# A decoder trunk on one core: order of weights and first tile in the K projection, first loads of the q,k and attention phases in parts, one modulation chunk fetched among the weights

## The diff under test

Four parts. In projection `k` only the first four weight pieces (bank 0) are split ahead of tile 0; the other eight come after tile 0's own split, on ScalarE and on VectorE. In the q,k phase the first 512 columns of rows are fetched, copied and subtracted in four parts, each with its semaphore, and the first product waits part by part. In attention the first four blocks of q, k and v are fetched by themselves, ahead of the rest and ahead of part of the constants, and the first two groups wait for them alone. In `vo` the modulation's chunk pair 0 is fetched inside the stream of weight pieces. The fetch of the next projection's first four pieces moves from right behind the weights into tile 1's step.

```diff
--- before.py
+++ after.py
@@ -340,6 +340,7 @@
         NP = KD // WK
         wk_in = [ph.sem(f"wk_in{g}") for g in range(NP)]
         h_in, hi_ready, lo_ready = ph.sem("h_in"), ph.sem("hi_ready"), ph.sem("lo_ready")
+        first_hi, first_lo, first_in = ph.sem("first_hi"), ph.sem("first_lo"), [ph.sem(f"first_in{g}") for g in range(NP)]
         w_dram = d["a_w_in"][0].rearrange("(p k) n -> p k n", k=KD)
 
         def macros(eng, step):
@@ -385,13 +386,14 @@
                     for k in range(KD):
                         if pieces is not None and k % WK == 0:
                             pe.wait_ge(wlo_ready, pieces + k // WK + 1)
+                            pe.wait_ge(first_lo, k // WK + 1)
                         for n, (a, b) in enumerate(((0, 0), (0, 1), (1, 0))):
                             ins = nc.tensor.matmul(out_bank, ws[:, b, k, cols], hT[:, j, a, k, :], start=(k == 0 and n == 0), stop=(k == KD - 1 and n == 2))
                     return ins
 
                 def step(m, j):
-                    pe.wait_ge(hi_ready, m + 1)
-                    pe.wait_ge(lo_ready, m + 1)
+                    wait_from(pe, hi_ready, m)
+                    wait_from(pe, lo_ready, m)
                     for h in range(2 * AH):
                         if h < AH:
                             wait_from(pe, k_ev, AH * (m - 1) + h + 1)
@@ -407,20 +409,28 @@
             def _(act):
 
 
+                def first_rows_hi(g):
+                    act.wait_ge(first_in[g], 16)
+                    rows = slice(g * WK, (g + 1) * WK)
+                    nc.scalar.activation(hT[:, 0, 0, rows, :], full[:, rows, :], ACT.Copy).then_inc(first_hi, 1)
+
                 def rows_hi(m, j):
-                    act.wait_ge(h_in, 16 * m + 16)
+                    act.wait_ge(h_in, 16 * m)
                     wait_from(act, g_done, m - 1)
                     nc.scalar.activation(hT[:, j, 0, :, :], full[:, :, :], ACT.Copy).then_inc(hi_ready, 1)
 
                 def load(m):
                     act.dma_start(full[:, :, :], d["hT"][:, :, ds(m * MACRO, MACRO)].rearrange("k p t -> p k t")).then_inc(h_in, 16)
 
-                load(0)
+                for g in range(NP):
+                    act.dma_start(full[:, g * WK:(g + 1) * WK, :], d["hT"][g * WK:(g + 1) * WK, :, 0:MACRO].rearrange("k p t -> p k t")).then_inc(first_in[g], 16)
                 for g in range(NP):
                     fw.wait(act, g, 4)
                     rows = slice(g * WK, (g + 1) * WK)
                     nc.scalar.activation(ws[:, 0, rows, 0:QK], fw.w[:, g, :, :], ACT.Copy).then_inc(whi_ready, 1)
-                rows_hi(0, 0)
+                    if g:
+                        first_rows_hi(g - 1)
+                first_rows_hi(NP - 1)
                 for g in range(NP):
                     act.wait_ge(wk_in[g], 32)
                     rows = slice(g * WK, (g + 1) * WK)
@@ -428,7 +438,10 @@
 
                 def step(m, j):
                     if not (isinstance(m, int) and m == NM - 1):
-                        act.wait_ge(lo_ready, m + 1)
+                        if isinstance(m, int) and m == 0:
+                            act.wait_ge(first_lo, NP)
+                        else:
+                            act.wait_ge(lo_ready, m)
                         settle(act, waited)
                         load(m + 1)
                         rows_hi(m + 1, 1 - j)
@@ -448,15 +461,18 @@
                     for g in range(NP):
                         dve.wait_ge(whi_ready, before + g + 1)
                         rows = slice(g * WK, (g + 1) * WK)
-                        raw = wst[:, rows, :] if before else fw.w[:, g, :, :]
-                        nc.vector.tensor_tensor(ws[:, 1, rows, cut], raw, ws[:, 0, rows, cut], ALU.subtract).then_inc(wlo_ready, 1)
+                        nc.vector.tensor_tensor(ws[:, 1, rows, cut], wst[:, rows, :], ws[:, 0, rows, cut], ALU.subtract).then_inc(wlo_ready, 1)
 
                 def rows_lo(m, j):
-                    dve.wait_ge(hi_ready, m + 1)
+                    dve.wait_ge(hi_ready, m)
                     nc.vector.tensor_tensor(hT[:, j, 1, :, :], full[:, :, :], hT[:, j, 0, :, :], ALU.subtract).then_inc(lo_ready, 1)
 
-                weights_lo(slice(0, QK), 0)
-                rows_lo(0, 0)
+                for g in range(NP):
+                    rows = slice(g * WK, (g + 1) * WK)
+                    dve.wait_ge(whi_ready, g + 1)
+                    nc.vector.tensor_tensor(ws[:, 1, rows, 0:QK], fw.w[:, g, :, :], ws[:, 0, rows, 0:QK], ALU.subtract).then_inc(wlo_ready, 1)
+                    dve.wait_ge(first_hi, g + 1)
+                    nc.vector.tensor_tensor(hT[:, 0, 1, rows, :], full[:, rows, :], hT[:, 0, 0, rows, :], ALU.subtract).then_inc(first_lo, 1)
                 weights_lo(slice(QK, WC), NP)
                 dve.wait_ge(b_in, 16)
 
@@ -2110,7 +2126,7 @@
         full_st, ones_ready = ph.sem("full_st"), ph.sem("ones_ready")
         w_rows = w_dram.rearrange("(p k) n -> p k n", k=KD)
         NC_IN = 1 + roped_out + 2 * modulated
-        FIRST = {"vo": KD // WK, "k": KD // WK * NBK, "v": 2, "q": 2}[which]
+        FIRST = {"vo": KD // WK, "k": KD // WK, "v": 2, "q": 2}[which]
         pieces = [(slice(k, k + WK), slice(g * CH, (g + 1) * CH)) for g in range(NBK) for k in range(0, KD, WK)]
         NPF, use = fw.NPF, {"vo": 0, "k": 5, "v": 8, "q": 11}[which]
         following = {"vo": (lambda: d["a_w_in"][0], 0), "k": (lambda: d["b_w_kv"], QW), "v": (lambda: d["b_w_q"][0], 0), "q": None}[which]
@@ -2185,7 +2201,10 @@
                             sp.dma_start(raw(n), w_rows[:, rows, col0 + cut.start:col0 + cut.stop]).then_inc(fw.w_in[n % NPF], 16)
                         if first_layer and n == 2 * NPF:
                             store_rows(0, 0)
-                    if following:
+                            lm.sync_stages(sp)[0][0](0, 0)
+
+                def next_weights(c, j):
+                    if following and isinstance(c, int) and c == 1:
                         sp.wait_ge(wlo_ready, len(pieces))
                         fw.load(sp, following[0](), following[1])
 
@@ -2199,10 +2218,11 @@
                     weights()
                     stages = [(lambda c, j: None if isinstance(c, int) and c < 2 else load(c, j), 3)]
                 if lm:
-                    stages += lm.sync_stages(sp)[:1]
+                    lm_load, lm_lead = lm.sync_stages(sp)[0]
+                    stages += [(later_tiles(lm_load) if first_layer else lm_load, lm_lead)]
                 if first_layer:
                     stages += [(lambda c, j: None if isinstance(c, int) and c == 0 else store_rows(c, j), 1)]
-                skewed(sp, stages + ([(store_rows, 1)] if fused else []) + [(store_roped, -1) if roped_out else (store, 0)] + (lm.sync_stages(sp)[1:] if lm else []))
+                skewed(sp, stages + ([(store_rows, 1)] if fused else []) + [(store_roped, -1) if roped_out else (store, 0)] + (lm.sync_stages(sp)[1:] if lm else []) + [(next_weights, 0)])
                 if fused:
                     cb.sync_end(sp)
                 if lm:
@@ -2318,7 +2338,7 @@
                             act.wait_ge(ones_ready, 1)
 
                 if fused:
-                    skewed(act, [(later_tiles(transposed), 1), (later_tiles(whole_rows), 1), (first_tile(transposed), 2), (first_tile(whole_rows), 2)]
+                    skewed(act, [(later_tiles(transposed), 1), (later_tiles(whole_rows), 1), (first_tile(transposed), 2), (first_tile(whole_rows), 2), (rest_of_weights, 2)]
                            + cb.scalar_stages(act) + [(turned, -1)])
                 else:
                     skewed(act, [(transposed, 1), (rest_of_weights, 1), (turned, -1) if roped_out else (values, 0)])
@@ -2377,7 +2397,7 @@
                     v.tensor_tensor(part[:, 3, g, :, :], m[:, :, 0, :], sin, ALU.mult).then_inc(ev, 1)
 
                 combining = cb.vector_stages(dve) if fused else []
-                stages = combining[:1] + [(first_tile(split), 2), (later_tiles(split), 1)] if fused else [(split, 1), (rest_of_weights, 1)]
+                stages = combining[:1] + [(first_tile(split), 2), (rest_of_weights, 2), (later_tiles(split), 1)] if fused else [(split, 1), (rest_of_weights, 1)]
                 if roped_out:
                     stages += [(lambda c, j: rotate(c, j, 0), 0)] + combining[1:2] + [(lambda c, j: rotate(c, j, 1), 0), (lambda c, j: rotate(c, j, 2), 0)]
                 skewed(dve, stages + (lm.vector_stages(dve) if lm else []))
@@ -2479,19 +2499,28 @@
         (c_in, s_ready, m_ready, p_ready, t_ready, pT_act, pT_dve, pv_ready, o_ready) = (
             ph.sem(s) for s in ("c_in", "s_ready", "m_ready", "p_ready", "t_ready", "pT_act", "pT_dve", "pv_ready", "o_ready"))
         in_sem, stored = ([ph.sem(f"{n}{j}") for j in range(2)] for n in ("in", "stored"))
+        first_in = ph.sem("first_in")
+        HEAD = 4
 
         with nc.Block() as block:
             @block.sync
             def _(sp):
```

(17 more changed lines are left out.)

## What the kernel has to compute

```python
mod = silu(c) @ ada_w[l] + ada_b[l]
sh1, sc1, g1, sh2, sc2, g2 = split(mod, 6)
h = x * (1.0 + sc1) + sh1
y = mlstm_mixer(h, a_w_in, ...)       # layer 0: proj = h @ a_w_in -> q, k, v, o_gate, gates
y = dilated_mixer(h, positions, k_sh, v_sh, b_w_q, b_w_o)   # layer 1
x = layer_norm(ALPHA * x + (1.0 + g1) * y, ...)
h = x * (1.0 + sc2) + sh2
x = layer_norm(ALPHA * x + (1.0 + g2) * hier_moe(h, ...), ...)
# after layer 0:
kv = (x @ b_w_kv).reshape(bsz, s, 2, B_GROUPS, B_HEADS, B_HEAD_DIM)
k_sh, v_sh = rope(kv[:, :, 0], positions), kv[:, :, 1]
```

## Baseline

| what | value |
|---|---|
| time, median of 3 runs | 4369.67 us (4368.86 to 4376.23) |
| time of the profiled execution | 4371.31 us |
| its span | 4369.3 us |
| mean granted TensorE clock | 0.929 |
| TensorE matmul busy | 3823.4 us, 88% |
| VectorE / ScalarE / GpSimd busy | 2186.8 / 1441.8 / 500.5 us |
| DMA, mean over the span | 217 GB/s |
| high half of one weight piece in projection `k`, ScalarE, x12 | 1057 ns median |
| low half of one weight piece in projection `k`, VectorE, x12 | 1224 ns median |
| TensorE waits for the first tile in projection `k` | 44.5 us, once |
| TensorE waits for the first rows in the q,k phase | 24.5 us, once |
| TensorE waits for the first attention loads | 18.7 us, once |
| TensorE waits for the modulation's partial sums in `vo` | 13.9 us, 2 times |

### Its profile

How to read it: one execution, slowest core, us unless ns; L and a number is a source line. 1 busy time by engine, 2 the same in 40 slices (tenths; PEclk the granted TensorE clock), 3 DMA queues, 4 the chain that set the end, 5 groups by cost and what they waited for, 6 DMA issues and landing times. The chain is left out here.

```text
span 4369.3 us, 54002 instructions
## 1 busy us (share of the span) xinstructions
PE 3823.4 (88%) x17360; PEld 2828.0 (65%) x17360; DVE 2186.8 (50%) x4789; ACT 1441.8 (33%) x3067; POOL 500.5 (11%) x457
## 2 busy tenths in 40 slices
PE   5999795979959999985998998989996959999990
PEld 3888674868736555554886776868885735555550
DVE  4222314865445555555764333225436845555557
ACT  2222202632233333332222113216565533333334
POOL 0010000000001111104540002331000001111103
PEclk8999897989969999997999999999998969999995
DMA  7343312643159999986646533225455349999988
GB/s 251 125 134 116 127 68 82 208 146 114 65 183 389 390 389 390 389 302 217 181 149 209 171 122 110 79 71 171 131 157 169 132 157 387 392 388 392 388 325 322
DMA packets 651484, 949.10 MB, mean 217 GB/s; under 512 B 31941, under 2 KB 522133, under 8 KB 630085
## 3 DMA queue, kind: packets, MB, share of 16 engines
q1 hardware_dynamic: 596358, 770.90, 51.3%
q0 software_dynamic: 27360, 99.63, 5.9%
q10 hardware_dynamic: 27632, 76.87, 4.4%
HBM read 745.38 MB, written 201.93 MB: 217 GB/s over the span
## 5 line engine op out<-in xcount | busy, mean ns | idle before, releaser
L1529 PE MATMUL ex_gu<-ex_wgu,ex_hT 128*128 128x512 f32 x2016 | 910.8, 595 | 6.9 <-ACT ex_hT L1584 6.9
L1529 PEld LDWEIGHTS ex_gu<-ex_wgu,ex_hT 128*128 128x128 f32 x2016 | 374.8, 191 | 383.8 <-issue 369.6
L1661 DVE TENSOR_TENSOR ex_wds<-ex_wd,ex_wds 128x2048 fp32r<-128x2048 f32 x126 | 288.9, 2293 | 247.0 <-ACT ex_wds L1591 247.0
L1547 PE MATMUL ex_acc<-ex_wds,ex_aT 128*128 128x512 f32 x1512 | 384.7, 403 | 7.7 <-DVE ex_aT L1657 7.7
L2238 PE MATMUL pvo_mm<-pvo_ws,pvo_hT 128*128 128x512 f32 x1536 | 361.8, 395 | 8.7 <-POOL pvo_hT L2389 8.7
L2238 PEld LDWEIGHTS pvo_mm<-pvo_ws,pvo_hT 128*128 128x128 f32 x1536 | 289.0, 190 | 72.7 <-POOL pvo_hT L2389 9.6
L1606 ACT ACTIVATE ex_sg<-ex_gu 128x256 f32<-128x256 f32 x126 | 48.3, 383 | 829.6 <-PE ex_gu L1529 829.6
L1547 PEld LDWEIGHTS ex_acc<-ex_wds,ex_aT 128*128 128x128 f32 x1512 | 277.4, 190 | 65.2 <-DVE ex_aT L1657 8.1
L978 PE MATMUL am_acc<-am_ws,am_yT 128*128 128x512 f32 x1152 | 295.1, 411 | 21.2 <-issue 15.0
L2238 PE MATMUL pq_mm<-pq_ws,pq_hT 128*128 128x512 f32 x1152 | 269.4, 394 | 21.3 <-POOL pq_hT L2389 20.5
L2238 PE MATMUL pv_mm<-pv_ws,pv_hT 128*128 128x512 f32 x1152 | 269.3, 394 | 16.3 <-DVE pv_hT L2362 13.0
(11 more groups left out here) (346 smaller groups left out, 5416.1 us busy)
## 6 DMA issues: line engine op xcount, KB each, us to landing
ex_wgu<-in_moe_w_gate_dram SPq DMA_DIRECT2D x126, 1024.0 KB, 8.8
ex_wgu<-in_moe_w_up_dram SPq DMA_DIRECT2D x126, 1024.0 KB, 12.1
ex_wd<-in_moe_w_down_dram SPq DMA_DIRECT2D x126, 1024.0 KB
ybuf_scratch<-ex_y ACTq DMA_DIRECT2D x126, 512.0 KB
pv_m_w<-in_ada_w_dram SPq DMA_DIRECT2D x16, 1536.0 KB, 8.1
pvo_r_w<-in_ada_w_dram SPq DMA_DIRECT2D x32, 512.0 KB
vo_scratch<-pvo_vo SPq DMA_DIRECT2D x16, 1024.0 KB
x_scratch<-am_x SPq DMA_DIRECT2D x32, 512.0 KB, 3.0
```

Source lines behind the costliest of these rows:

```text
L1529: ins = nc.tensor.matmul(gu[j][:, :, :], hT[:, j, k, :], wgu[:, jw, k, :, :], start=(k == 0), stop=(k == KD - 1))
L1547: ins = nc.tensor.matmul(acc[half][:, :], aT[:, hi_a, k, :], wds[:, j, hi_w, k, half * CH:(half + 1) * CH], start=(k == 0 and n == 0), sto ...
L1661: nc.vector.tensor_tensor(wds[:, j, 1, :, :], wd[:, j, :, :], wds[:, j, 0, :, :], ALU.subtract).then_inc(wlo_ready, 1)
```

## Measured

New time over old: 0.9951, so close to no change.

The changed kernel took 4351.49 us (median of 6 runs, 4342.35 to 4355.13) against 4371.61 us before (6 runs beside it). The ratio is 0.9951, interval 0.9938 to 0.9964: 21 us faster, between 16 and 27. The profiled execution took 4342.35 us with a span of 4340.4 us and a clock of 0.930; it is the fastest of the six, and what part of that was luck is told further down.

A forecast was written before the change was run, and what follows sets the result against it. The prediction took TensorE as busy 88% of the span, with TensorE or the attention chain pacing what follows each phase's head. Gains 9 + 11 + 1 + 4 = 25 us gave about 4345 us, range 4336 to 4356.

The forecast's parts named there:

- attention's 4 us: Attention: first scores start near 2947 instead of 2955.2, the third group's near 2956 instead of near 2960; 4 us gained.
- The first projection: Projection vo: the modulation chunk, fetched among the weights, is there when VectorE gets to it; net 9 us gained.
- 2 us for that delay: Projection vo: the chunk's 1 MB among the weights delays the last weight pieces by perhaps 2 us.
- The q,k phase: Head of q,k: only the last quarter's copy and subtraction, about 2 us, follow the landing; first product ends some 11 us earlier.
- the wait after bank 0: Projection k: tile 0 starts near 1986, but most of the 15 us turns into this wait; 1 to 2 us stay.
- the way to no gain: Whole kernel: mean granted clock 0.929 falls by 0.006, costing about 25 us; 4372 us; chance within 0.2% 0.08, slower 0.02.

## Afterwards

### Why the prediction was right in its total, and where its steps missed

The change was forecast at 4345 us from 4369.67, a gain of 25, and the timed runs showed 4351.49, a gain of 21 against the 4371.61 beside them. The range of 4336 to 4356 held it. The single steps did worse than their sum: attention's 4 us did not come, and some 3 us in projection `k` came from a part of the change that the forecast had priced at nothing. These two nearly cancel, and that is luck.

**The main cause of the gain is that in projection `vo` SyncE no longer waits ahead of the modulation chunk. A part of the change that the forecast did not price is enough for that: the fetch of the next projection's first weights moved from right behind the weights into tile 1's step.** Done alone on the kernel before, this move gives a ratio of 0.9968 (0.9954 to 0.9982), 14 of the 21 us. In its profile projection `vo` ends 10.7 us earlier and projection `k` is 3.1 us shorter. The new place of the modulation chunk among the weights removes the same wait in another way: done alone it gives 0.9983 (0.9973 to 0.9993), 7 us, with `vo` 8.5 us earlier. The two do not add: with both, `vo` ends 8.8 us earlier.

The rest of the gain is most likely the q,k phase's fetch in four parts. That phase took 217.2 or 217.3 us in all four profiles with it and 227.5 to 227.9 us in all four without it. How much of these 10 us reaches the time of the launch is less certain; the last paragraph of this part says why. With this part and the modulation chunk's new place both undone, so that the moved fetch, tile 0 first in `k` and attention's first part were left, the ratio was 0.9969 (0.9959 to 0.9980), the same as with the moved fetch alone. So by these two kernels nothing can be seen in the time of tile 0's early start and of attention's first part.

**The first projection: right size, half the cause.** The forecast read that VectorE waits 11.04 us for the modulation chunk, and gave the whole 9 us to the chunk's new place among the weights. The size was right: 8.8 us at the last product. But with the chunk back in its old place and the fetch moved, the projection ended at 433.0 us, 1.8 us earlier than the changed kernel's 434.8, although its first product came 1.2 us later (48.9 against 47.7). The chunk's place was one way to remove the wait, and not the reason for it. SyncE issues transfers in program order, and ahead of the chunk stood a fetch that itself waited 6.8 us for the last weight piece to be split. With only this fetch moved, the chunk was issued 10.0 us earlier (62.61 instead of 72.62) and VectorE started on it 10.1 us earlier; from issue to use it took 8.3 us in both. The row of the wait named the transfer that came last; what held it up was one step further back, in SyncE's waits. The chunk among the weights works too, with 8.5 us when done alone, but once the fetch is out of the way it only delays the last weight pieces: the last one is split at 69.9 us before, at 72.3 us in the changed kernel, at 73.0 us with the chunk's move alone and at 69.6 us with the chunk put back. The forecast's 2 us for that delay were a little low (2.4 to 3.1 measured against before).

**The q,k phase: right within the phase.** The forecast said that only the last quarter's copy and subtraction stand behind the landing, and that the first product ends some 11 us earlier. The phase became 10.6 us shorter, and nothing of it was lost later in the phase. The last quarter's copy and subtraction take 1.06 and 1.22 us, where the whole took 3.62 and 4.43. The last part did not land sooner: it is copied from 453.81, 12.9 us behind the phase's first issue at 440.94, against 11.1 us before (460.81 from 449.76). The gain comes from what is done while the later parts are under way: the first part is copied from 446.77, and the products start on it at 449.23. By the Trainium skill, "DMA: Bandwidth & Descriptors", section "Issuing engines are not separate DMA queues", transfers started by ScalarE and by SyncE run on the same 16 DMA engines and interleave. The trace agrees: the rows that ScalarE fetches come no sooner in parts, while SyncE fetches eight pieces of weights beside them.

**Projection k: the wait after bank 0 was right, its gain came from elsewhere.** The forecast said that tile 0's early start turns into a wait after bank 0, because tile 1's transposes stand behind eight more weight pieces and a combine, and that 1 to 2 us stay. The wait is there, 13.89 us, and tile 1's transposes came 2.5 us earlier within the phase. Put on the clock of before, tile 0 started at 1986.0 (1986 was forecast) and tile 1's transposes at 2011.6 (2012 was forecast). But the early start is worth nothing in the phase's length: in the changed kernel with only the fetch of the next weights put back to its old place it took 353.1 us against 353.5. With the old order of weights and tile 0 and the fetch moved it took 350.7, and with the fetch moved alone on the kernel of before 350.4. The moved fetch is what shortens this phase, by about 3 us. The forecast had put it at nothing. The traces show where it may come from, though no run isolates it: GpSimd's wait for the gathered rows of tile 3 is 7.1 to 8.0 us in the three profiles with the fetch in its old place, some 30 to 45 us into the phase, and 4.0 to 4.6 us in the five with it moved.

The changed kernel's own profile shows 342.8 us for this phase, 10.7 less than before. Two other profiles with the same code in this phase show 349.9 and 350.2, so the other 7 us are this one execution's. Timeline of the changed kernel (PE and POOL), and then of the kernel whose attention part was eight blocks, same code in this phase:

```profile
2007.41 2.41 POOL L1930 TENSOR_TENSOR pk_y<-pk_y 128x1024 f32<-128x1024 f32 x1 [4.66 <-DMA pk_y<-ybuf_scratch,pk_destb]
2013.13 1.83 POOL L2416 TENSOR_TENSOR pk_roped<-pk_part 128x768 f32<-128x768 f32 x1
2020.21 1.47 PE L2267 MATMUL pk_rt<-pk_ident,pk_roped 128*128 128x128 f32 x12
```

```profile
2013.22 2.37 POOL L1930 TENSOR_TENSOR pk_y<-pk_y 128x1024 f32<-128x1024 f32 x1 [7.79 <-DMA pk_y<-ybuf_scratch,pk_destb]
2019.59 1.85 POOL L2416 TENSOR_TENSOR pk_roped<-pk_part 128x768 f32<-128x768 f32 x1
2026.92 2.82 PE L2267 MATMUL pk_rt<-pk_ident,pk_roped 128*128 128x128 f32 x12 [4.33 <-POOLq L2418]
```

GpSimd sums the gathered rows of tile 4, issues the next gather, and only then builds the first rotated tile that TensorE transposes. In the changed kernel's profile tile 4's rows came after a wait of 4.66 us, the rotated tile was begun 69.5 us into the phase, and TensorE didn't wait. In the other the wait was 7.79 us, the rotated tile came 4.5 us later in the phase, and TensorE waited 4.33 us for it and then ran slower (2.82 us for the transposes instead of 1.47). Why that gather landed sooner in one execution stays open. These 7 us are most of what one profile showed beyond the timed gain, and that profile was also the fastest of its six runs.

**Attention: the 4 us were won, and lost again in whole or in part while the clock was low.** The forecast put the third group's scores 4 us earlier, and they came 3.9 us earlier within the phase (2924.47 from 2910.64, against 2959.91 from 2942.22). Still the phase took 351.5 us against 351.2. TensorE now starts on four blocks and then waits 1.56 us for the rest, and the granted clock stays at 0.50, its lower level of 1.2 GHz, for about another 9 us; before it was at 1.00 (2.4 GHz) from the third group on. The third and fourth groups' scores take 2.08 us instead of 1.14. The third group's row, before and then changed:

```profile
2959.91 1.14 PE L2533 MATMUL at_bs<-at_k,at_q 64*128 64x256 f32 x8
```

```profile
2924.47 2.08 PE L2564 MATMUL at_bs<-at_k,at_q 64*128 64x256 f32 x8 [1.56 <-DMA at_v<-v_scratch]
```

Four profiles of this code took 351.5, 348.8, 348.6 and 352.8 us: the clock was back up about 9 us behind the wait in the first and the last, and about 3.5 us behind it in the other two, which kept some 2 us of the gain. Three profiles of the code before took 351.2, 350.5 and 350.5. The mean of either is 350.4 to 350.7, so no gain of this part can be seen. With eight blocks fetched by themselves the first scores start 1 us later than with four, there is no second wait, the clock is at 1.00 about 5 us behind the first scores, and the phase took 346.7 us in its one profile (not seen in the timed runs: ratio 0.9960 with it, 0.9951 with four blocks). The DMA engines were as busy there as with four blocks, so the traffic alone does not keep the clock low. The Trainium skill, "TensorE: Matmul & The Clock Gate", section "HAM oscillation — how this bites in real kernels", tells of bursts of matmuls with waits for data between them, where each burst pays for a slow start anew. The four profiles with one such wait agree as far as they go: in all of them the scores behind it ran slow at first (1.82 to 2.08 us instead of 1.14). The Trainium skill says on the same page, in "What's actually happening", that how many matmuls run slow at a start varies from run to run. The spread of the four profiles, 3.5 to 9 us, agrees.

**The mean clock.** As the way to no gain the forecast had named a mean granted clock lower by 0.006. It didn't come: 0.930 in the changed kernel's profile against 0.929.

**What stays open.** How much of the q,k phase's 10 us the launch keeps. In three kernels without the four parts (the fetch moved alone, the chunk moved alone, and the changed kernel with both the chunk and the four parts undone) the gains of `vo`, q,k, `k` and attention sum to 14.9, 8.2 and 13.0 us, and the timed runs show 14.0, 7.4 and 13.5. In three that have the four parts and differ from the changed kernel elsewhere (fetch put back in `k`, order put back in `k`, eight blocks in attention) they sum to 22.1, 23.4 and 26.5 us, and the timed runs show 12.7, 13.1 and 17.5, each with an interval of some 5 us either way. So 9 to 10 us are missing there. Some 3 of them may be found between attention's last score and the first transposes of the next phase: 34.5 to 34.8 us in the four profiles with the parts, 31.5 to 33.6 in the four without. Where the others go, and why what is done in the q,k phase should show there, is not known. Nor is why the kernel with only the old order of weights and tile 0 put back is at 0.9970 (0.9959 to 0.9980), some 8 us behind the changed kernel's 0.9951 (0.9938 to 0.9964), when its phases differ from the usual ones by less than 2 us each. The changed kernel was timed beside other runs of the kernel before than these, the intervals just overlap, and a part of its 21 us may be chance.

### What to carry to other kernels

When an engine waits for a transfer, look next at the queue that issued it: what stood ahead of it in program order, and whether one of those waited for something itself. A fetch for a later phase belongs behind everything that the present phase's first tiles need. When two changes remove the same wait, try each alone: their gains don't add, and the one that was meant to do it may be the weaker. And give a first part of the data that is large enough to last until the rest lands: here a start on four blocks bought a second wait and slow scores behind it, and one profile with eight blocks had neither.

### What the runs showed of the hardware that was not expected

The same code for the same phase took 342.8, 349.9 and 350.2 us in three profiles of kernels that differ only in other phases. In the fastest of them GpSimd summed the gathered rows of tile 4 at 63.8 us into the phase, 3.8 us sooner than in the one of 350.2 us, and the phase was 7 us shorter. A single profile is no measure of what a part of a change is worth at this size.

A wait of TensorE some 5 us behind its first scores was followed by about 9 us at the lower level of the granted clock in two of four profiles (waits of 1.56 and 3.40 us), and by about 3.5 us in the two others (2.12 and 2.14 us). The length of the wait alone doesn't tell which.
